# Three attentions on one core: the transpose that spreads the inverse row sums is issued one step later, among the transposes of the following step

## The edit

The spread of step s moves from iteration s+2 to iteration s+3, behind the transposes of step s+1 (in the MLA attention also behind all transposes of that iteration). The wait for the output buffer (`ev`) moves to the first product of a step. The semaphore `pv`, on which ScalarE's copy of the spread tiles, the loads of the next pair but one and the reuse of the inverses' buffer wait, is now counted up by the spread and no more by the last product. The loop has one iteration more at its end.

```diff
 
     nc = cr.nc
     qk, mx, pr, tra, trb, tea, teb, inv, pv, rc, ev, link, lt, own_ok, gated = cr.sems(
-        name, "scores maxima probs turned0 turned1 placed0 placed1 inverses products scales outputs dve late_loaded own_masks gated")
+        name, "scores maxima probs turned0 turned1 placed0 placed1 inverses finished scales outputs dve late_loaded own_masks gated")
     ld = cr.sems(name, "loaded0 loaded1")
     tr, te = (tra, trb), (tea, teb)
     NS, NPR = len(steps), steps[-1].pair + 1
@@ -1843,46 +1843,46 @@
 
             def spread(s):
 
-                if s % 2 == 0 and s >= 4:
-                    pe.wait_ge(ev, s // 2 - 1)
                 pe.wait_ge(inv, s + 1)
-                nc.tensor.transpose(o_bank(s)[:, 2 * P + s % 2 * P:2 * P + (s % 2 + 1) * P], rinv[:, s % 3].rearrange("p h d -> p (h d)"), cr.const(C_ID))
+                nc.tensor.transpose(o_bank(s)[:, 2 * P + s % 2 * P:2 * P + (s % 2 + 1) * P], rinv[:, s % 3].rearrange("p h d -> p (h d)"),
+                                    cr.const(C_ID)).then_inc(pv, 1)
 
             def values(G):
 
                 s = step_of[G]
                 s_, g = steps[s], G - goff[s]
+                if g == 0 and s % 2 == 0 and s >= 4:
+                    pe.wait_ge(ev, s // 2 - 1)
                 o = o_bank(s)[:, s % 2 * P:(s % 2 + 1) * P]
                 for n, blk in enumerate(s_.groups[g]):
                     for h in range(2):
                         if n == 0:
                             pe.wait_ge(te[h], G + 1)
-                        last = nc.tensor.matmul(o[h * HD:(h + 1) * HD], s_.pv[blk][1](h), t_buf[:, h, g, n * P:(n + 1) * P],
+                        nc.tensor.matmul(o[h * HD:(h + 1) * HD], s_.pv[blk][1](h), t_buf[:, h, g, n * P:(n + 1) * P],
                                          start=(blk == 0), stop=(blk == len(s_.pv) - 1), skip_group_check=True)
-                if g == len(s_.groups) - 1:
-                    last.then_inc(pv, 1)
-
-            for s in range(NS + 2):
+
+            for s in range(NS + 3):
                 np_ = len(steps[s].pieces) if s < NS else 0
-                ng = len(steps[s - 2].groups) if s >= 2 else 0
+                ng = len(steps[s - 2].groups) if 2 <= s < NS + 2 else 0
                 if full_keys:
                     for m in range(max(np_, ng)):
                         if m < np_:
                             scores(s, m)
                         if m < ng:
                             turn(goff[s - 2] + m)
-                    if ng:
-                        spread(s - 2)
+                    if s >= 3:
+                        spread(s - 3)
                 else:
                     if ng:
                         turn(goff[s - 2])
-                    if ng == 1:
-                        spread(s - 2)
+                    if s >= 3 and ng < 2:
+                        spread(s - 3)
                     for m in range(np_):
                         scores(s, m)
                     if ng == 2:
                         turn(goff[s - 2] + 1)
-                        spread(s - 2)
+                        if s >= 3:
+                            spread(s - 3)
                 for g in range(ng):
                     values(goff[s - 2] + g)
 
```

## What the kernel has to compute

```python
def one_block(args):                                     # fox: one block of 128 queries
    qi, fqi, i = args
    s = jnp.einsum('bhqd,bhkd->bhqk', qi, kt)
    s = s + fqi[..., None] - fk[:, :, None, :]
    s = jnp.where(kpos[None, :] <= qpos[:, None], s, -jnp.inf)
    p = jax.nn.softmax(s, axis=-1)
    return jnp.einsum('bhqk,bhkd->bhqd', p, vt)
...
def gqa_attend(q, k, v, mask, sink, scale):              # window
    s = jnp.einsum('bqhgd,bkhd->bhgqk', q, k).astype(jnp.float32) * scale
    ...
    p = jax.nn.softmax(s, axis=-1)
    return jnp.einsum('bhgqk,bkhd->bqhgd', p.astype(v.dtype), v)
```

## Baseline

| what | value |
|---|---|
| median of 3 runs | 4546.93 us |
| profiled execution, its own time | 4549.36 us |
| its span | 4547.6 us |
| TensorE matmul busy (PE) | 4204.4 us, 92% |
| VectorE busy (DVE) | 2375.6 us, 52% |
| ScalarE busy (ACT) | 1140.1 us, 25% |
| GpSimd busy (POOL) | 229.6 us, 5% |
| spreads in fox (line 1849) | 64, from 1157.6 to 1434.0 us |
| spreads in the window attention | 40, from 1805.5 to 1952.0 us |
| spreads in MLA | 32, from 3392.6 to 3669.6 us |

### One profiled run, no edit

One profiled execution on the slowest core, in us unless ns is written; L12 is line 12 of the kernel. 1 busy time (PEld: TensorE's weight loads), 2 busy tenths in 40 slices (PEclk: granted clock), 3 DMA queues, 4 the chain that ended last, 5 costly groups with the idle time before them and its releaser, 6 DMA issues. The chain is left out here.

```text
span 4547.6 us, 66952 instructions
## 1 busy us (share of the span) xinstructions
PE 4204.4 (92%) x26760; PEld 2668.5 (59%) x26760; DVE 2375.6 (52%) x4884; ACT 1140.1 (25%) x2569; POOL 229.6 (5%) x281
## 2 busy tenths in 40 slices
PE   7997899999898999997999999989999995999997
PEld 3443756888566788664555555558757773433442
DVE  5408434433666544745555555534435546666664
ACT  2011222212564322732200000021135532110001
POOL 0100000000221000000001000000000000000000
PEclk8997999999999999997999999999999996999998
DMA  7658210222321212116666776740160014888886
GB/s 281 242 89 337 78 74 36 92 93 102 140 84 56 82 55 99 32 48 234 238 262 247 276 269 265 275 152 26 61 219 20 20 44 159 316 333 327 341 333 222
DMA packets 133315, 757.04 MB, mean 166 GB/s; under 512 B 14080, under 2 KB 52736, under 8 KB 97648
## 3 DMA queue, kind: packets, MB, share of 16 engines
q1 hardware_dynamic: 107600, 669.78, 39.1%
q0 software_dynamic: 20272, 64.76, 5.2%
q10 hardware_dynamic: 5232, 19.63, 1.2%
HBM read 663.46 MB, written 91.19 MB: 166 GB/s over the span
## 5 line engine op out<-in xcount | busy, mean ns | idle before, releaser
L440 PE MATMUL psum<-w_ring,arena 128*128 128x256 f32 (+1 forms) x2784 | 611.8, 378 | 19.3 <-PEq L199 8.3
L440 PEld LDWEIGHTS psum<-w_ring,arena 128*128 128x128 f32 x2784 | 523.6, 192 | 91.0 <-issue 20.8
L3320 PE MATMUL psum<-arena 128*64 128x512 f32 x2048 | 452.5, 594 | 0.0
L3348 PE MATMUL psum<-arena 128*128 128x512 f32 x1024 | 444.9, 592 | 0.5 <-DVE arena L3617 0.5
L440 PE MATMUL psum<-arena,w_ring 128*128 128x256 f32 x1600 | 354.9, 381 | 6.5 <-DVE arena L495 3.5
L3320 PE MATMUL psum<-w_ring,arena 128*64 128x512 f32 x1536 | 343.8, 597 | 2.3 <-issue 2.3
L440 PEld LDWEIGHTS psum<-arena,w_ring 128*128 128x128 f32 x1600 | 302.8, 191 | 50.6 <-DVE w_ring L536 3.6
L3348 PEld LDWEIGHTS psum<-arena 128*128 128x128 f32 x1024 | 192.1, 190 | 230.5 <-issue 230.5
L3320 PEld LDWEIGHTS psum<-arena 128*64 128x64 f32 x2048 | 144.9, 137 | 277.3 <-issue 277.3
L3469 ACT ACTIVATE arena<-psum 128x512 f32<-128x512 f32 x128 | 76.6, 598 | 909.2 <-PE psum L3320 909.2
L1828 PE MATMUL psum<-arena 64*128 64x256 f32 (+5 forms) x1056 | 289.1, 512 | 8.7 <-PEq L1445 3.5
(11 more groups left out here) (431 smaller groups left out, 5447.8 us busy)
## 6 DMA issues: line engine op xcount, KB each, us to landing
w_ring<-in_wstream SPq DMA_DIRECT2D x162, 2048.0 KB, 10.3
arena<-in_wstream SPq DMA_DIRECT2D x97, 2048.0 KB, 7.9
x_rows<-arena SPq DMA_DIRECT2D x26, 512.0 KB, 2.8
w_ring<-in_wstream ACTq DMA_DIRECT2D x6, 2048.0 KB, 8.5
arena<-x_rows SPq DMA_DIRECT2D x18, 512.0 KB, 7.2
xn_rows<-arena POOLq DMA_DIRECT2D x18, 512.0 KB, 7.1
arena<-f_rows SPq DMA_DIRECT2D x8, 1024.0 KB, 7.6
arena<-x_rows SPq DMA_DIRECT2D x8, 1024.0 KB, 9.2
```

Source lines behind the costliest of these rows:

```text
L440: last = self.cr.nc.tensor.matmul(out, l, r, start=(start and k == 0), stop=(k == len(pairs) - 1), skip_group_check=True)
L3320: last = nc.tensor.matmul(cr.bank[bank][HT * h:HT * (h + 1), :], left[:, k], right[:, 4 * h + k, :], start=(start and k == 0), stop=(k == ...
L3348: last = nc.tensor.matmul(cr.bank[YB[h]][:, :], hid[:, k], W[4 + h][:, k, :], start=(k == 4), stop=(k == 3))
```

## Forecast, written ahead of the run

The prediction took TensorE to bound the attentions: 38.6 us of its waits at the spread, less a fifth to a quarter coming back, leaves about 30 us off 4547 us, so 4517 us, range 4507 to 4536 us.

## Measured

The kernel after takes 4500.38 us (median of 4 runs, 4499.25 to 4509.55) and the kernel before 4546.4 us in the same set: 46 us less, ratio 0.99 with a 95% interval of 0.9886 to 0.9913, which is a gain of 40 to 52 us.

What follows compares the result with a forecast made beforehand.

Steps and rivals of the forecast that it cites:

- TensorE bounds the attentions, so its idle time is what can be won: In the attentions TensorE has the most work, busy 89 of 100 us in fox, so only its standstill can be won.
- Nothing to win in MLA: In MLA TensorE is busy 286.7 of 290 us, so next to nothing can be won there.
- The ceiling is 30.9 + 7.7 = 38.6 us: TensorE's waits at the spread, 24 in fox and 12 in the window attention, are the most that can be won.
- A fifth to a quarter comes back as other waits, so about 30 us remain: In the short steps, part of the 38.6 us returns as waits for exponentials, maxima or placed transposes; about 30 us stay.
- The later counter could expose the pair loads, 26 us: In fox, six later pairs' loads each exposed by one 4.4 us step: 4573 us, unlikely; slower by over 0.2% got 0.04.
- VectorE's 1.58 us behind TensorE's 1.22 us: In one wait of fox TensorE idles 1.22 us for the inverses, then VectorE idles 1.58 us for the scores.

## Looking back

### Why the prediction had the cause right and the size too small

The main cause of the measured gain of 46 us is that the spread, the transpose of the inverse row sums, no longer stops TensorE ahead of the scores. Before, TensorE waited there 36 times for VectorE's copy of the inverses, 30.9 us in fox and 7.7 us in the window attention; after, these waits are zero. In the traces TensorE's idle time in the two attentions fell by 37.9 us, the same matmuls took 5.3 us less, and the rest of the 46 us is MLA (0.3 us) and what lies within the spread of the runs. With the spread merely moved behind the scores of its own iteration, and nothing else changed, 5.5 us of waits were left and the kernel took 4508.0 against 4545.5 us. Moved the other way, ahead of the transposes, the waits grew to 69.2 us and the kernel took 4601.7 us.

Point by point:

- *TensorE bounds the attentions, so its idle time is what can be won.* Right for most of the gain. In fox it was busy 248.5 of 282.9 us and is busy 245.6 of 249.3 us now.
- *Nothing to win in MLA.* Right: 298.5 against 298.2 us. With the new order in fox alone the whole kernel took 4510.4 us, 35.1 us less than before; the window attention, which the full change shortens from 153.6 to 144.0 us, has nearly all of the rest.
- *The ceiling is 30.9 + 7.7 = 38.6 us.* Wrong, and the smaller part of the miss. The waits are what TensorE does nothing in, but what runs around them got cheaper too: the same matmuls of fox and the window attention take 5.3 us less busy time at a higher granted clock (0.99 and 1.00 for 0.97 and 0.99). With the 37.9 us of idle time and 0.3 us in MLA that makes 43.5 us. The kernel with the spread ahead of its transposes shows the link from the waits to the clock in the other direction: with 18.8 us more of waits in fox (49.7 against 30.9), fox's clock fell to 0.87 and its matmuls took 20.4 us longer. But not all of the 5.3 us is owed to the removed waits. Twice in fox, for 3.4 and 3.5 us, the clock was at 0.50 right behind a wait of 1.99 us, and after the change no such stretch is left; half of their time, 3.4 us, is an estimate of what they cost. The rest of the difference lies in the first microseconds of fox (10.2 us at 0.50 before, 6.8 us after) and of the window attention (3.4 us before, none after). No run shows that the new order shortens these: the kernel with the spread behind the scores has 10.2 us in fox and 6.8 us in the window attention.
- *A fifth to a quarter comes back as other waits, so about 30 us remain.* Wrong, and the larger part: the 8.6 us taken off were 0.7 us in the traces (38.6 us of waits went and TensorE's idle time fell by 37.9 us), which is 7.9 us of the difference between 30 and 46. In fox 0.3 us came back, as waits of the products for copied transposes. The prediction had no row for this term. Its reason, that exponentials, maxima or copied transposes would now hold TensorE in the short steps, overlooks what it had itself read just before: VectorE was waiting for the scores that the spread held up. Its waits for scores in fox fell from 59.7 to 25.9 us. Each of the two engines waited for the other in a ring, and moving the spread out of it freed both.
- *The later counter could expose the pair loads, 26 us.* It did not: no wait for a load appears after the change, so the low chance for this was right.
- *4517 us, 4507 to 4536.* The time is 4500.4 us, 17 us under the forecast and below the range. 38.6 us with nothing deducted would have given 4508 us, 43.5 us gives 4503, and the last 2.5 us lie within the spread of the runs (the interval of the gain is 40 to 52 us).

### What to carry to other kernels

An instruction that nobody needs soon must not stand, with a wait, ahead of one that another engine is waiting for: here moving one small transpose behind the scores gave 37.5 of the 46 us. To tell whether a removed wait comes back, look whether the engine that was waited for was itself waiting for the first one right behind the wait (VectorE's 1.58 us behind TensorE's 1.22 us); then both gain, and here only 0.7 of 38.6 us came back. And for TensorE, a removed stall should be priced with the clock, since a wait of 2.62 us in the kernel with the spread moved forward, and two of seven waits of 2.0 us in the kernel before, were followed by matmuls at the lower level.

### What the runs showed of the hardware that was not expected

TensorE's clock fell behind short stalls inside an otherwise busy stage. In the kernel with the spread ahead of its transposes, one wait of 2.62 us was followed by 9.6 us at a granted clock of 0.50, and four scores took 2.08 instead of 1.13 us. Of the 56 us that this kernel lost, 31 us are added waits and 23 us slower matmuls (20.4 in fox, 2.9 in the window attention, where most of the time at the lower level is the entry). Shorter waits did it at times: in fox of the kernel before, two of the seven waits of 2.0 us were followed by 3.4 and 3.5 us at 0.50 and the other five by none. DMA traffic is no condition: behind a wait of 2.17 us the clock was at 0.51 for 3.5 us with the DMA engines idle. The Trainium skill, in "TensorE: Matmul & The Clock Gate", Part 1: The HAM clock gate, says that the throttled state is the default and activity is what releases it; the trace agrees, with TensorE busy and the clock at 1.00 before it stood for 2.62 us, and the clock at 0.50 after that.

A copy on VectorE took over three times as long beside GpSimd. In fox of the kernel before, 31 of the 64 copies that repeat the inverses run beside a GpSimd instruction and take 0.67 to 0.79 us (0.78 us where it is the multiplication); the 33 others take 0.23 us. One of each:

```profile
1405.08 0.72 POOL L1814 TENSOR_TENSOR arena<-arena 128x256 f32<-128x256 f32 x1 [6.64 <-DVE arena L1974]
1405.11 0.78 DVE L1983 COPY small<-small 128x128 f32<-128x128 f32 x1
...
1409.42 0.23 DVE L1983 COPY small<-small 128x128 f32<-128x128 f32 x1
```

With the first of these copies a wait of TensorE of 1.99 us ended, at 1405.94 us, so a part of such waits, 0.55 us at most each by these durations, is likely to be GpSimd's. The Trainium skill, in "GPSIMD Engine Reference", 1. Specifications, says that GpSimd shares its SBUF interfaces with VectorE and contends with those of VectorE's instructions that have two SBUF inputs or run in a 2-port mode. The trace agrees in that this copy takes 0.78 us beside GpSimd and 0.23 us without it; the mode of the copy it does not show. In the window attention, where GpSimd does nothing, the 40 copies take 227 ns on average. No kernel without this GpSimd work was run, so its part in the waits is not shown. The slow copies stand in the kernel after as well, where nothing waits for them.
